# Mixers spread over two feed-forward blocks, attention in four-head units, and norm sums taken in the last down phase

**Profiler page.** One profiled execution on the slowest core, in us unless ns is written; L12 is line 12 of the kernel. 1 busy time (PEld: TensorE's weight loads), 2 busy tenths in 40 slices (PEclk: granted clock), 3 DMA queues, 4 the chain that ended last, 5 costly groups with the idle time before them and its releaser, 6 DMA issues.

```text
span 5654.2 us, 73201 instructions; the slowest of 8 cores (5640.9 to 5654.2 us)
## 1 busy us (share of the span) xinstructions
PE 5077.7 (90%) x25080; PEld 2328.8 (41%) x25080; DVE 2387.4 (42%) x4738; ACT 1736.9 (31%) x3429; POOL 381.1 (7%) x725
## 2 busy tenths in 40 slices
PE   6988798799998979879999898887999989889798
PEld 2444343344444434334444343443444434344343
DVE  2255454532335545543223554554332455455432
ACT  1132433421124343342112433434111243343322
POOL 0000000000000000000000000000000000000000
PEclk9999899899999989989999899898999989899899
DMA  6444344444434535335443453443444435345254
GB/s 131 75 82 78 57 82 68 71 80 72 78 68 78 87 59 89 62 58 87 72 80 67 71 98 55 77 79 59 81 72 81 73 59 97 55 78 88 41 93 95
DMA packets 115817, 428.87 MB, mean 76 GB/s; under 512 B 12800, under 2 KB 12928, under 8 KB 105216
## 3 DMA queue, kind: packets, MB, share of 16 engines
q0 software_dynamic: 103824, 402.73, 42.1%
q1 hardware_dynamic: 11632, 21.45, 1.2%
HBM read 818.43 MB, written 8.39 MB: 146 GB/s over the span
## 4 chain that ended last, share of the span: by engine, by line
PE 82%; ACT 8%; DVE 5%; issue 3%; SPq 1%; DMA 0%; DVEq 0%; ACTq 0%
PE pf L458 41%; PE pf L478 21%; PE pm L535 8%; PE pm L862 4%; ACT scr L768 3%; DVE pm L747 2%; PE pm L684 2%; PE pm L419 2%; PE pm L791 1%; ACT L768 1%; ACT L463 1%; DVE mx L749 1%; ACT scr L795 1%; PE pm L806 1%; SPq L390 1%
## 5 line engine op out<-in xcount | busy, mean ns | idle before, releaser
L458 PE MATMUL pf<-nF,ringF 128*128 128x512 bf16 x11264 | 2651.1, 392 | 6.4 <-DVE nF L429 3.4
L458 PEld LDWEIGHTS pf<-nF,ringF 128*128 128x128 bf16 x11264 | 1113.9, 101 | 1377.1 <-issue 203.6
L478 PE MATMUL pf<-aT,ringF 128*128 128x512 bf16 x5632 | 1256.6, 379 | 0.5 <-DMA ringF<-w_d 0.5
L465 DVE TENSOR_TENSOR aT<-pf,sgt 128x512 bf16<-128x512 f32 x704 | 485.2, 689 | 1431.0 <-PE pf L458 1269.1
L463 ACT ACTIVATE sgt<-pf 128x512 f32<-128x512 f32 x704 | 419.1, 596 | 1797.2 <-PE pf L458 1733.0
L478 PEld LDWEIGHTS pf<-aT,ringF 128*128 128x128 bf16 x5632 | 550.3, 98 | 659.1 <-issue 5.2
L482 DVE SCALAR_TENSOR_TENSOR hT<-pf,hT 128x512 f32<-128x512 f32 x512 | 348.9, 689 | 683.5 <-PE pf L478 678.8
L535 PE MATMUL pm<-ringM,nM 128*128 128x512 bf16 x2048 | 500.2, 383 | 25.9 <-DVE nM L429 22.5
L157 POOL DMA_DIRECT2D ringF<-w_gu x352 | 186.0, 529 | 2505.0 <-PE pf L458 1685.2
L791 PE MATMUL pm<-ident,scr 128*128 128x128 bf16 x992 | 111.4, 278 | 255.3 <-ACT scr L768 252.1
L410 ACT ACTIVATE sqb<-hT 128x512 bf16<-128x512 f32 x416 | 228.8, 618 | 307.2 <-PE pm L419 277.8
(11 more groups left out here) (89 smaller groups left out, 3093.9 us busy)
## 6 DMA issues: line engine op xcount, KB each, us to landing
ringF<-w_gu POOLq DMA_DIRECT2D x352, 512.0 KB, 5.9
ringF<-w_d POOLq DMA_DIRECT2D x128, 704.0 KB, 6.7
ringM<-w_r POOLq DMA_DIRECT2D x64, 1024.0 KB, 9.4
ringM<-w_o POOLq DMA_DIRECT2D x128, 256.0 KB, 7.8
ringM<-w_aq POOLq DMA_DIRECT2D x16, 1024.0 KB, 10.1
hT<-xT SPq DMA_DIRECT2D x4, 2048.0 KB, 18.9
yT<-hT SPq DMA_DIRECT2D x4, 2048.0 KB, 7.5
cs_t<-c_rope SPq DMA_DIRECT2D x16, 256.0 KB, 10.0
```

What stands on the lines that cost most here:

```text
L458: A('pe', lambda e, b=b, a=a, k=k: e.matmul(PF[b][:], ringF_t[:, off + a:off + a + 128], nF[:, sub, k, :], start=(k == 0), stop=(k == KC - ...
L465: A('dve', lambda e, b=b: e.tensor_tensor(out=aT[:, f, sub, :], in0=PF[b][:], in1=sg, op=ALU.mult), [('pf', b), ('sg', sub)], [('aT', f, s ...
L478: A('pe', lambda e, b=b, a=a, f=f: e.matmul(PF[b][:], ringF_t[:, off + a:off + a + 128], aT[:, f, sub, :], start=(f == 0), stop=(f == HF - ...
```

**Starting point.**

| | us |
|---|---|
| time, median of 3 runs (lowest, highest) | 6159.15 (5658.67, 9325.53) |
| the profiled execution's own time | 5655.75 |
| its span | 5654.2 |
| TensorE busy, share of the span | 5077.7, 90% |
| VectorE busy, share | 2387.4, 42% |
| ScalarE busy, share | 1736.9, 31% |
| chain that ended last | TensorE 82%, ScalarE 8%, VectorE 5%, issue 3% |
| mean granted clock of TensorE | 0.944 |

**Task.**

```python
def swiglu(h, w_gate, w_up, w_down):              # 1024 -> 2816 -> 1024
    return (jax.nn.silu(h @ w_gate) * (h @ w_up)) @ w_down

h = x
for l in range(DEPTH):                            # 4
    h = h + 0.5 * swiglu(rms_norm(h, ffn1_norm[l]), ffn1_w_gate[l], ffn1_w_up[l], ffn1_w_down[l])
    u = rms_norm(h, mix_norm[l])
    aq, ak, av, rq, rk, rv, rg = jnp.split(u @ w_in[l], IN_SPLITS, axis=-1)
    a = sliding_window_sink_attention(aq, ak, av, attn_sinks[l])  # 8 heads of 64, 2 KV heads, window 128:
                                  # p = exp(s - m); out = (p / (sum(p) + exp(sink - m))) @ v
    r = multiscale_retention(rq, rk, rv, rg, ret_gn_w[l])         # 4 heads of 128, chunks of 128,
                                  # a state carried from chunk to chunk, GroupNorm, silu gate
    h = h + jnp.concatenate([a, r], axis=-1) @ w_out[l]
    h = h + 0.5 * swiglu(rms_norm(h, ffn2_norm[l]), ffn2_w_gate[l], ffn2_w_up[l], ffn2_w_down[l])
return rms_norm(h, final_norm)
```

**Patch.** The order of stages is new. After the first two stages, block 2 of layer l on a half is followed at once by block 1 of layer l+1 on the same half, and the two carry the mixer of both tiles of the other half, one tile beside each (`mA`, `mB`); at the boundary between them the output projection of the first tile is written around the two norms. Two mixers stay in one block: that of the first half of layer 0 and that of the second half of layer 3. In a block with `feed`, the sums of squares for its successor are taken chunk by chunk in the last down phase, in `PF` banks 2 and 3, while the down chunks use banks 0 and 1. Attention goes in units of four heads (8 units per tile) with fixed banks: `PM` 0 and 1 scores, 2 transposes, 3 output. The first input tiles are loaded in four pieces each, two of them later, and the final norm is stored in halves.

```diff
-SIDE_FRAC = 0.80
...
+    stages = [(0, 0, 0), (0, 0, 1)]
     for l in range(nl):
+        for half in (0, 1):
+            stages.append((l, 1, half))
+            if l < nl - 1:
+                stages.append((l + 1, 0, half))
...
+            for q in range(4):
+                ks = slice(2 * q, 2 * q + 2)
+                rec.add('sp', lambda e, ts=ts, t=t, ks=ks: e.dma_start(out=hT[:, t, ks], in_=xT[ks, :, ts].rearrange("k p s -> p k s")),
+                        reads=after, writes=[('h', t, k) for k in (2 * q, 2 * q + 1)], dma_sem=f'x{t}_{q}')
...
+            def feed_sq(dc, sub):
+                i = (2 * dc + sub) % 4
+                t = 2 * half + sub
+                A('act', lambda e, i=i: e.activation(out=feed_buf(i), in_=hT[:, t, dc, :], func=AF.Square),
+                  [('h', t, dc)], [('sgq', i)])
+
+            def feed_mm(dc, sub):
+                i = (2 * dc + sub) % 4
+                A('pe', lambda e, i=i: e.matmul(PF[2 + sub][:], onesd[:], feed_buf(i), start=(dc == 0), stop=(dc == KC - 1)),
+                  [('sgq', i), 'onesd'], [('pf', 2 + sub)])
...
-                b = nbF()
+                if feed and hf == 1:
+                    b = (2 * dc + sub) % 2
+                    bk['f'] = 0
+                else:
+                    b = nbF()
...
                             down(hf, dc, sub)
+                            if feed and hf == 1:
+                                if chunk >= 2:
+                                    feed_mm((chunk - 2) // 2, chunk % 2)
+                                feed_sq(dc, sub)
...
-            def att_s(qb, jp):
+            def att_s(i):
+                qb, jp = i // 2, i % 2
...
-                for g in range(2):
-                    bks[(qb, g, jp)] = nbM(hold=True)
...
-                if jp == 1:
-                    A('dve', lambda e: e.scalar_tensor_tensor(out=nm_t[:, pr, :], in0=mx_t[:, pr, :], scalar=-0.125,
-                                                              in1=nsink[:, l * 8:(l + 1) * 8], op0=ALU.mult, op1=ALU.min),
+                sl = slice(l * 8 + jp * 4, l * 8 + jp * 4 + 4)
+                A('dve', lambda e: e.scalar_tensor_tensor(out=nm_t[:, pr, :], in0=mx_t[:, pr, :], scalar=-0.125,
+                                                          in1=nsink[:, sl], op0=ALU.mult, op1=ALU.min),
...
-            def att_t(qb):
+            def att_t(i):
...
+                pb = PM[2][:].bitcast(BF16)
...
+                c = kinds[0] * 512
+                A('act', lambda e: e.activation(out=scb(8 + 2 * (i % 2), 2)[:, c:1024], in_=pb[:, c:1024], func=AF.Copy),
+                  [('pm', 2)], scn(8 + 2 * (i % 2), 2))
...
-            for qb in range(NB + 1):
-                if qb < NB:
-                    S_(2, lambda qb=qb: att_s(qb, 0))
-                    S_(3, lambda qb=qb: att_s(qb, 1))
-                if qb < NB:
-                    S_(10, lambda qb=qb: att_e(qb))
-                if qb >= 1:
-                    S_(6, lambda qb=qb: att_t(qb - 1))
-                    S_(4, lambda qb=qb: att_v(qb - 1))
+            NU = 2 * NB
+            for i in range(NU + 2):
+                if 0 <= i - 1 < NU:
+                    S_(4, lambda i=i: att_e(i - 1))
+                if 0 <= i - 2 < NU:
+                    S_(2, lambda i=i: att_t(i - 2))
+                    S_(3, lambda i=i: att_v(i - 2))
+                elif i - 2 < 0 and i >= 1:
+                    S_(5, lambda: None)
+                if i < NU:
+                    S_(4, lambda i=i: att_s(i))
...
-        def run_stage(main, side):
+        def run_stage(main, side, frac):
...
-                while si < len(side) and sd < st * done / (mt * SIDE_FRAC):
+                while si < len(side) and sd < st * done / (mt * frac):
...
+        def boundary(feed_mm, fins, fill):
+            fill = [f for _, f in fill]
+            n = len(fill)
+            cut = [0, min(1, n), min(4, n), n]
+            for f in fill[cut[0]:cut[1]]:
+                f()
+            feed_mm(KC - 1, 0)
+            fins[0]()
+            feed_mm(KC - 1, 1)
+            for f in fill[cut[1]:cut[2]]:
+                f()
+            fins[1]()
+            for f in fill[cut[2]:cut[3]]:
+                f()
...
+        m0, _ = ffn(0, 0, 1, (0, 1, 0))
+        run_stage(m0, mixer_norm(0, 0) + mixer_body(0, 0) + mixer_norm(0, 1) + mixer_out(0, 0) + mixer_body(0, 1)
+                  + [(8, lambda: None)] + mixer_out(0, 1), 0.80)
         for l in range(nl):
-            run_stage(ffn(l, 0, 0, (l, 0, 1)), [])
-            run_stage(ffn(l, 0, 1, (l, 1, 0)), mixer2(l, 0))
-            run_stage(ffn(l, 1, 0, (l, 1, 1)), mixer2(l, 1))
-            last = l == nl - 1
-            run_stage(ffn(l, 1, 1, None if last else (l + 1, 0, 0)), (final_steps(0) + final_steps(1)) if last else [])
-        for c_, f_ in final_steps(2) + final_steps(3):
-            f_()
+            for half in (0, 1):
+                last = l == nl - 1
+                ml, mh = (l, 1) if half == 0 else (l + 1, 0)
+                a, b = 2 * mh, 2 * mh + 1
+                if not last:
+                    nxt = (l, 1, 1) if half == 0 else (l + 1, 1, 0)
+                    mA, fmm = ffn(l, 1, half, None, feed=True)
+                    mB, _ = ffn(l + 1, 0, half, nxt)
+                    run_stage(mA, mixer_norm(ml, a) + mixer_body(ml, a) + mixer_norm(ml, b), 1.0)
+                    boundary(fmm, feed_fins(l + 1, 0, half), mixer_out(ml, a))
+                    run_stage(mB, mixer_body(ml, b) + [(8, lambda: None)] + mixer_out(ml, b), 0.80)
+                elif half == 0:
+                    mA, _ = ffn(l, 1, 0, (l, 1, 1))
+                    run_stage(mA, mixer_norm(ml, a) + mixer_body(ml, a) + mixer_norm(ml, b) + mixer_out(ml, a) + mixer_body(ml, b)
+                              + [(8, lambda: None)] + mixer_out(ml, b), 0.80)
+                else:
+                    mA, fmm = ffn(l, 1, 1, None, feed=True)
+                    run_stage(mA, final_steps(0) + final_steps(1), 0.5)
+                    boundary(fmm, [lambda sub=sub: final_fin(2 + sub, PF[2 + sub], ('pf', 2 + sub)) for sub in range(2)], [])
```

More of the change, by code:

```diff
@@ L219, in prep_weights @@
     out['c_gnw'] = _c(inp['ret_gn_w'][:L].reshape(L * 4, 128).T)
-    out['c_sink'] = _c(np.broadcast_to(inp['attn_sinks'][:L].reshape(1, L * 8), (128, L * 8)))
+    sk = inp['attn_sinks'][:L].reshape(L, 2, 2, 2).transpose(0, 2, 1, 3)
+    out['c_sink'] = _c(np.broadcast_to(sk.reshape(1, L * 8), (128, L * 8)))
     return out
@@ L273, in unit @@
         lst.append(dict(key=key, size=WSIZE[name], src=dram[name][l, u]))
+    stages = [(0, 0, 0), (0, 0, 1)]
     for l in range(nl):
[L276 to L284, removed]
+        for half in (0, 1):
+            stages.append((l, 1, half))
+            if l < nl - 1:
+                stages.append((l + 1, 0, half))
+    for l, which, half in stages:
+        g, d = ('w_gu1', 'w_d1') if which == 0 else ('w_gu2', 'w_d2')
+        for hf in (0, 1):
+            for f in range(HF):
+                fc = hf * HF + f
+                unit(schedF, (l, which, half, 'gu', fc), g, l, fc)
+            for p in range(4):
+                unit(schedF, (l, which, half, 'd', hf * 4 + p), d, l, hf * 4 + p)
+    for l in range(nl):
         for t in range(NT):
@@ L333, in build @@
         var_t = sb("var", [128, 8], F32)
[L334 to L337, removed]
+        mx_t = sb("mx", [128, 2, 4], F32)
+        nm_t = sb("nmx", [128, 2, 4], F32)
+        den_t = sb("den", [128, 2, 4], F32)
+        es_t = sb("esk", [128, 2, 4], F32)
         PF = [es.enter_context(nc.psum_tensor(f"pf{i}", [128, TS], F32)) for i in range(4)]
@@ L374, in A, with load_x @@
             rec.add(eng, fn, reads=reads, writes=writes)
-        def load_x(t):
+        def load_x(t, after=()):
             ts = slice(t * TS, (t + 1) * TS)
-            rec.add('sp', lambda e, ts=ts, t=t: e.dma_start(out=hT[:, t], in_=xT[:, :, ts].rearrange("k p s -> p k s")),
-                    writes=[('h', t, k) for k in range(KC)], dma_sem=f'x{t}')
+            for q in range(4):
+                ks = slice(2 * q, 2 * q + 2)
+                rec.add('sp', lambda e, ts=ts, t=t, ks=ks: e.dma_start(out=hT[:, t, ks], in_=xT[ks, :, ts].rearrange("k p s -> p k s")),
+                        reads=after, writes=[('h', t, k) for k in (2 * q, 2 * q + 1)], dma_sem=f'x{t}_{q}')
         def load_rope(t):
@@ L391, in build @@
                     writes=[('c', name)], dma_sem=f'c{i}')
-        load_x(2)
-        load_x(3)
+        load_x(1)
         A('dve', lambda e: e.memset(onesd[:], 1.0 / D), [], ['onesd'])
@@ L397, in build, with norm_fin, norm_steps @@
         ringF.pump()
-        ringM.pump()
         sqc = dict(n=0)
-        def norm_steps(t, dst, dname, cbase, rstd, rname, m=1):
+        def norm_fin(t, bank, bname, dst, dname, cbase, rstd, rname, each=None):
+            A('act', lambda e: e.activation(out=rstd[:], in_=bank[:], func=AF.Ln, bias=NORM_EPS, scale=1.0),
+              [bname], [rname])
```

(148 more changed lines are left out.)

21 lines of the change are left out of this document (8 added, 13 removed).

**Estimate beforehand.** The prediction took TensorE to bound the kernel. 5656 - 470 (spread mixers) - 95 (mixers in one block) - 20 (start and tail) + 30 (table switches) gave about 5100 us, range 4950 to 5290.

**After the run.** The changed kernel took 1.02 times the time before, 95% interval 1.0148 to 1.0252: it is slower, by 1.5 to 2.5%. Its profiled execution took 5763.69 us, the one of before 5655.75 us, 108 us less. (The medians, 5992.06 us after and 5908.93 us before, also hold executions in which one die ran at a lower clock; the ratio leaves them out.)

A forecast was written before the change was run, and what follows sets the result against it.

The forecast's parts named there:

- attention's waits: Three waits per query block on the exponentials, 393 us in all; nearly all should go in the spread mixers.
- The step that failed: About 9 us (first block) and 6 us (second) of matmuls per spread attention unit cover roughly 5 us of latency.
- The spread mixers: Six of eight two-tile mixers get two feed-forward blocks instead of one: about 470 us off, out of 578.
- The two mixers that stay in one block: Mixers still beside one feed-forward block keep about half of their 193 us loss: 95 us off.
- start and tail: Split input loads and the earlier final norm: perhaps 20 us off the first 100 us and the tail.
- The table switches: On ScalarE, 64 more to the exponential and as many back, 164 us, mostly hidden: 30 us added.
- The way to slower: Each of 128 smaller units still holds TensorE through blocked VectorE evictions: 393 us doubles, about 6050 us, chance 0.03.

**Why the prediction was wrong.**

**The main cause.** I forecast 5100 us, because attention's waits would nearly vanish. Before, three of them made 393 us: the transposes (252.1) and the scores (67.6) waited for the exponentials, and the value matmuls (73.8) for ScalarE's copy of the transposed probabilities. In the changed kernel the first two are gone, and the third has grown to 471 us, at 126 of the 128 attention units. The copy comes late because it is written, and run, behind the next unit's exponentials on ScalarE. Two kernels show it. With the value matmuls written one unit later, and TensorE's other work in its order, that wait went and the time fell from 5763.69 to 5410.6 us, where the kernel before took 5648.07 us on the same chip. With TensorE's order kept and the copy written ahead of the exponentials, the time fell to 5503.51 us. In one unit of the changed kernel's trace the copy's input was ready at about 1024.0 us and it began at 1027.48, behind the exponentials, a table load and a silu. The Trainium skill states, in *TensorE: Matmul & The Clock Gate*, section "Architectural detail: the array is 16× 32×32, not 1× 128×128", that ScalarE and VectorE are strictly first in, first out; the trace agrees. The order is not the whole miss: 5410.6 us still lies above the range that I gave, 4950 to 5290 us.

**The step that failed.** I set about 9 and 6 us of block matmuls per unit, in the first and the second of the two blocks that share a mixer, against about 5 us of latency and concluded that the wait was covered. That counts a unit's whole share. What covers a wait is what TensorE has between the two instructions of the dependent pair, and the order in the code was exponentials of unit i-1, transposes of i-2, values of i-2: one block step of 1.89 us between transposes and values, in the unit shown, against about 4.5 us from the transposes' end to the copy's end (1027.48 + 1.02, from 1024.0). The loop in the diff shows this order; I read from it only that the transposes came one unit later. The kernel before had the same order, with its copy behind the next block's exponentials. By its code its transposes first needed a PSUM bank that these exponentials had to empty, so most of the waiting showed there; the change gave the transposes a bank of their own, and the wait showed one step on, at the copy. That reading fits the waits, but no run tried it alone.

**The spread mixers: the size.** I took 470 us off for six mixers spread over two blocks, 80% of what mixers packed into one block lost. A pair of blocks with a two-tile mixer took 695 us before. The new stages with the eight-head attention of before bring it to 675.5 us, the change as written to 702.8 us, and the value matmuls one unit later to 653.5 us. By the trace of before, a pair's work at full clock is about 599 us, worked out as half of 460 + 0.92 x 801. So some 96 us of a pair were lost; the new stages alone won back a fifth of that, not four fifths, and even the better order less than half. With the eight-head attention in the new stages the block's own matmuls waited 118 us for VectorE, which did not show in the trace of before; some 53 us of these lie in the last down phase with two banks. What the two banks cost by themselves was not tried.

**The two mixers that stay in one block.** I took 95 us off for them. By where the blocks start in the two traces, the blocks that carry them took 506.0 and 509.9 us, against 463.6 and 464.6 before: 88 us more. The new units alone, in the old order of stages, agree: 6003.15 us against 5648.07 on the same chip, 44 us more for each of eight packed mixers. Halving the unit did not halve its wait: it was about 5.3 us per four-head unit there (641 us in 120 waits), against 6.1 us per eight-head block before (393 us over 64 blocks). That the table load and the copy's place in the queue, which stay, are the reason is read from the order in the code; no run separates them. With the value matmuls one unit later the two blocks took 475.1 and 478.7 us, still 26 us more than before.

**The sum as measured.** By the same starts of blocks: two packed mixers, +88; six spread pairs, +43 together; the start and the first block, -15 (TensorE is busy 70.52 instead of 55.60 us of the first 100 us); the last block with the final norm, -7, where I had set 20 off for start and tail. That is about +108, the measured difference.

**The table switches.** I expected 64 more to the exponential and as many back. The exponential's went from 64 to 94, and all loads of the table from 261 to 297. That is 46 us on ScalarE (36 x 1.28); the kernel with the value matmuls one unit later has the same 297 loads and is 353 us faster, so their number was not the cause. One of them, 1.28 us, does lie between the exponentials and the copy in the unit shown, and so is part of the wait there.

**The way to slower.** My sentence on it named the right pattern, every smaller unit holding TensorE as a whole block does, but by another route (VectorE's queue blocking evictions), and was priced at 6050 us with a chance of 0.03. In the changed kernel ScalarE's queue was the one that blocked. The route by VectorE did show with the eight-head attention in the new stages: VectorE stood 6.80 us for the exponentials, and the block's next matmuls 6.89 us for the eviction written behind them, part of the 118 us.

**What to carry to other kernels.**

When work is interleaved in a hand-written program order, follow each dependent pair of the waiting engine (here transposes and values) through the queue of the engine between them: list what that engine was given ahead of the middle step, add the durations, and compare with what the waiting engine has between the pair, not with the length of the whole unit. Halving a unit does not halve a wait that is made of fixed pieces; it can double how often it is paid. Two ways out were measured here: one unit more between the pair won 353 us, and the middle step written ahead of the next unit's long ones won 260. The two together, and deeper rotations, were not tried.

**What the runs showed of the hardware.**

A switch of ScalarE's table cost hardly more than its load. In the timeline of the changed kernel the last exponential ends at 1025.67 (1025.48 + 0.19), the load begins at 1025.69, lasts 1.28 and the silu begins at 1026.99. The Trainium skill, in *ScalarE: Activation LUTs*, section "What ACT_TABLE_LOAD costs", gives 1283 ns for the load and about 1380 ns for a drain, 2.66 us in all. The load's length agrees; no second piece shows, and here the measurement decides.

Waits also cost clock. Behind a wait of 2.92 us, eight block matmuls took 3.08 us instead of 1.89; TensorE's granted clock was 1.00 ahead of the wait and 0.61 over these matmuls. Over 100 us of a packed mixer, with TensorE 55% busy, the granted clock was 0.78, and over 100 us without a mixer, with TensorE busy throughout, 1.00. Moving the value matmuls one unit later, which took away 471 us of waits and brought up others, went with the same: the granted clock of five pairs was 0.98 instead of 0.95.
